# Expert rounds of two half tiles of 64 slots, with the second half's weights copied to a fixed place

**Profiler page.** The page is one execution under the profiler, slowest core; times in us unless marked ns, Lnnn a source line. Parts: engine busy times, 40 slices in busy tenths (PEclk is TensorE's granted clock), DMA queues, the critical chain, the costliest instruction groups (busy, mean ns, idle before and its releaser), DMA issues. The chain is left out here.

```text
span 1539.7 us, 20687 instructions
## 1 busy us (share of the span) xinstructions
PE 1370.8 (89%) x7461; PEld 798.2 (52%) x7462; DVE 817.5 (53%) x1728; ACT 443.4 (29%) x963; POOL 241.9 (16%) x405
## 2 busy tenths in 40 slices
PE   3899996988989899999959998999991699999995
PEld 2555553666734466666636666554441444444542
DVE  0422222896677788989965555334246334444443
ACT  3221111232255466766135555001111000000000
POOL 0000002003010011111100000000000234555553
PEclk8899998998989999999989999999995699999998
DMA  8500005763031422421050000643227389886762
GB/s 323 184 3 5 32 29 143 222 202 53 11 86 48 153 75 81 133 71 57 30 200 1 2 1 2 206 138 113 92 89 254 103 271 322 283 306 225 268 225 82
DMA packets 141420, 197.23 MB, mean 128 GB/s; under 512 B 31958, under 2 KB 107670, under 8 KB 141110
## 3 DMA queue, kind: packets, MB, share of 16 engines
q1 hardware_dynamic: 120092, 151.43, 30.2%
q0 software_dynamic: 17760, 41.42, 7.8%
q10 hardware_dynamic: 3482, 3.23, 0.8%
HBM read 159.23 MB, written 53.42 MB: 138 GB/s over the span
## 5 line engine op out<-in xcount | busy, mean ns | idle before, releaser
L2281 PE MATMUL ps<-ex_wgu,ex_xT 128*128 x416 | 184.5, 597 | 1.3 <-ACT ex_xT L2319 0.8
L1391 DVE TENSOR_SCALAR_CACHE_REDUCE tk_eq<-sc,tk_cand 128x512 bf16<-128x512 f32 (+4 forms) x155 | 146.8, 1007 | 0.0
L2281 PEld LDWEIGHTS ps<-ex_wgu,ex_xT 128*128 128x128 f32 x416 | 77.5, 191 | 89.9 <-issue 89.9
L1325 PE MATMUL ps<-zT,gt_w 128*128 128x352 f32 (+1 forms) x384 | 120.9, 468 | 0.0
L1797 PE MATMUL ps<-hT,mergedT 128*128 128x512 f32 (+1 forms) x288 | 118.6, 594 | 1.7 <-PEq L1692 1.7
L1325 PE MATMUL ps<-hT,gt_w 128*128 128x352 f32 (+1 forms) x336 | 105.8, 468 | 0.0
L1325 PEld LDWEIGHTS ps<-zT,gt_w 128*128 128x128 f32 x384 | 73.0, 190 | 44.0
L2301 PE MATMUL ps<-ex_wd,ex_hidT 128*128 x208 | 93.6, 593 | 0.7 <-DVE ex_hidT L2354 0.7
L1354 ACT ACTIVATE mask<-sc,tk_cand 128x384 bf16<-128x384 f32 (+1 forms) x62 | 82.3, 1329 | 15.0 <-DVE tk_cand L1407 15.0
L1325 PEld LDWEIGHTS ps<-hT,gt_w 128*128 128x128 f32 x336 | 63.8, 190 | 38.5
L1797 PEld LDWEIGHTS ps<-hT,mergedT 128*128 128x128 f32 (+1 forms) x288 | 50.3, 184 | 64.4 <-issue 64.1
(11 more groups left out here) (481 smaller groups left out, 2263.3 us busy)
## 6 DMA issues: line engine op xcount, KB each, us to landing
ex_wgu<-in_w_gate SPq DMA_DIRECT2D x16, 1024.0 KB, 6.1
ex_wgu<-in_w_up SPq DMA_DIRECT2D x16, 1024.0 KB, 11.5
ex_wd<-in_w_down SPq DMA_DIRECT2D x16, 1024.0 KB, 7.0
sp_ada_w<-in_w_ada SPq DMA_DIRECT2D x9, 1024.0 KB
merge_left_dram<-qiT SPq DMA_DIRECT2D x8, 544.0 KB, 6.3
mg_gb<-gate_b_dram SPq DMA_DIRECT2D x8, 544.0 KB, 4.0
mergedT<-merge_left_dram SPq DMA_DIRECT2D x8, 544.0 KB, 5.0
u<-in_w_ada SPq DMA_DIRECT2D x2, 2048.0 KB, 13.3
```

The source lines that it names most:

```text
L1325: i = nc.tensor.matmul(m.ps[:, seq % 8, 0:n], lhs, rhs[:, k, lo:lo + n], start=k == 0, stop=k == nk - 1)
L1391: return v.tensor_scalar(junk[j], m.sc[0:r, c:c + w], scalar, 0.0, op, ALU.add, accum_out=cnt[0:r, j:j + 1])
L2281: j = nc.tensor.matmul(m.ps[:, 2 + b, :], xT[:, b, k, :], wgu[:, bass.ds(at, 1), k, :].rearrange("p o n -> p (o n)"), start=k == 0, stop=k ...
```

**Old kernel.**

- median of 3 runs: 1544.67 us (1540.17 to 1546.98)
- the profiled execution, its span: 1539.7 us
- TensorE matmuls (PE) busy over the span: 1370.8 us, 89%
- VectorE / ScalarE / GpSimd busy: 53% / 29% / 16%
- gate and up matmuls, records: 416, in 26 rounds of 16
- first gate and up matmul: 1218.0 us
- landing of a gate load / the up load behind it / a down load, 1 MB each: 6.1 / 11.5 / 7.0 us after issue

**Task.**

```python
def hier_moe(h, w_rg, b_rg, w_re, b_re, w_gate, w_up, w_down):
    ...
    g_idx = jnp.argmax(g_logits, axis=-1)
    ...
    top_v, top_i = lax.top_k(e_in, TOP_K_IN_GROUP)
    top_w = jax.nn.softmax(top_v, axis=-1) * g_w
    eid = g_idx[:, None] * EXPERTS_PER_GROUP + top_i
    combine = jnp.sum(jax.nn.one_hot(eid, N_EXPERTS, dtype=f32) * top_w[..., None], axis=1)
    hid = jax.nn.silu(jnp.einsum('nd,edf->nef', t, w_gate)) * jnp.einsum('nd,edf->nef', t, w_up)
    out = jnp.einsum('nef,efd->nd', hid * combine[..., None].astype(hid.dtype), w_down)
    return out.reshape(shp)
```

**Modification.** An expert's slots are padded to 64. A round has two halves, each with an expert of its own: its matmuls are two, one for each 64 columns of the array, which write partitions 0 to 63 and 64 to 127 of the same PSUM bank. The first half's weights are read from the ring at a place in a register; ScalarE copies the second half's from the ring to one of two fixed buffers, for gate and up two rounds ahead. ScalarE waits for the loads itself; SyncE no longer counts them for TensorE. An expert is done with the round that holds its last half.

```diff
-MAXT = (2 * NT + NE * P) // P
+SLOTS = P // 2
+MAXT = -(-((2 * NT + NE * SLOTS) // SLOTS) // 2)
...
-                step(ts(exi[:, 0, :], base[:, TILES, :], P - 1.0, None, ALU.add))
-                step(ts(exi[:, 1, :], exi[:, 0, :], 7, None, ALU.logical_shift_right))
+                step(ts(exi[:, 0, :], base[:, TILES, :], SLOTS - 1.0, None, ALU.add))
+                step(ts(exi[:, 1, :], exi[:, 0, :], 6, None, ALU.logical_shift_right))
...
+                step(v.scalar_tensor_tensor(m.half_place[:, :], te[:, 1, :], -float(RING), te[:, 0, :], ALU.mult, ALU.add))
...
+                step(ts(m.loads_needed[:, :, :], need[:, :, :], 16.0, None, ALU.mult))
+                step(ts(exi[:, 0, :], done, 1.0, None, ALU.add))
+                step(ts(m.expert_done[:, :], exi[:, 0, :], 1, None, ALU.logical_shift_right))
+                step(ts(exi[:, 1, :], done, 3.0, None, ALU.add))
+                step(ts(m.loops[:, 0:1], exi[:, 1, NE - 1:NE], 2, None, ALU.logical_shift_right))
...
-                weights_here(0)
                 for e in range(RING, NE):
-                    weights_here(e - RING + 1)
                     used = sp.value_load(m.expert_done[0:1, e - RING:e - RING + 1], min_val=1, max_val=MAXT)
...
-                    pe.wait_ge(here, ready)
+                    pe.wait_ge(wgc, n + 1)
...
                     for k in range(KD):
-                        j = nc.tensor.matmul(m.ps[:, 2 + b, :], xT[:, b, k, :],
-                                             wgu[:, bass.ds(at, 1), k, :].rearrange("p o n -> p (o n)"),
-                                             start=k == 0, stop=k == KD - 1)
+                        for x in range(2):
+                            half = slice(SLOTS * x, SLOTS * (x + 1))
+                            weights = wgu2[b][:, k, :] if x else wgu[:, bass.ds(at, 1), k, :].rearrange("p o n -> p (o n)")
+                            j = nc.tensor.matmul(m.ps[half, 2 + b, :], xT[:, b, k, half], weights,
+                                                 start=k == 0, stop=k == KD - 1)
...
+                    pe.wait_ge(wdc, n + 1)
...
+                            for x in range(2):
+                                half = slice(SLOTS * x, SLOTS * (x + 1))
+                                cols = slice(512 * c, 512 * (c + 1))
+                                weights = wd2[b][:, f, cols] if x else wd[:, bass.ds(at, 1), f, cols].rearrange("p o n -> p (o n)")
+                                j = nc.tensor.matmul(m.ps[half, 4 + c, :], hidT[:, b, f, half], weights,
+                                                     start=f == 0, stop=f == 1)
...
+                def second_gate_up(i, b):
+                    n = 2 * i + b
+                    at, loads = second(n), needed(n)
+                    for x in range(RING):
+                        act.wait_ge(m.gu_loaded[x], loads[x] * 2)
+                    wait(act, gp, n - 1)
+                    nc.scalar.copy(wgu2[b], wgu[:, bass.ds(at, 1), :, :].rearrange("p o k n -> p (o k) n")).then_inc(wgc, 1)
...
                 def body(i):
                     for b in range(2):
                         silu(i, b)
+                        second_down(i, b)
                         xts(i + 1, b)
+                        second_gate_up(i + 1, b)
```

More of the change, by code:

```diff
@@ L1937, in load_gate_up @@
         engine.dma_start(m.wgu[:, e % RING, :, FD * j:FD * (j + 1)],
-                         x.rearrange("o (k p) n -> p (o k) n", p=P)).then_inc(m.wl[e % RING], 16)
+                         x.rearrange("o (k p) n -> p (o k) n", p=P)).then_inc(m.gu_loaded[e % RING], 16)
 def load_down(engine, m, A, e):
     x = expert_at(e)
-    engine.dma_start(m.wd[:, e % RING, :, :], A.w_down[x:x + 1].rearrange("o (k p) n -> p (o k) n", p=P)).then_inc(m.wl[e % RING], 16)
+    engine.dma_start(m.wd[:, e % RING, :, :], A.w_down[x:x + 1].rearrange("o (k p) n -> p (o k) n", p=P)).then_inc(m.dn_loaded[e % RING], 16)
 def routing(nc, m, A):
@@ L1960, in routing @@
         exi = sb("rt_experts_int", [P, 2, NE], I32)
-        te = sb("rt_te", [P, 4, MAXT])
-        cmp = sb("rt_cmp", [P, MAXT, NE])
+        te = sb("rt_te", [P, 2, 2 * MAXT + 4])
+        cmp = sb("rt_cmp", [P, 2 * MAXT + 4, NE])
         iota = sb("rt_iota", [P, P], I32)
@@ L1970, in routing @@
         code = sb("rt_code", [P, MAXT])
+        need = sb("rt_need", [P, RING, MAXT + 2])
         io, chain, ex1, ex2, ea, mr, pp, oh, tp = (m.sem("rt_" + n) for n in (
@@ L2065, in _ @@
                 step(tt(start, done, tiles, ALU.subtract))
-                step(ts(start, start, float(P), None, ALU.mult))
+                step(ts(start, start, float(SLOTS), None, ALU.mult))
                 step(tt(tot[:, :, :], base[:, 0:TILES, :], bc(start, 1, TILES), ALU.add))
@@ L2083, in _ @@
                 tt(place[:, :, :], bc(iota[:, :], 1, 2 * TILES), bc(at[:, 0, :], 2, P), ALU.is_equal).then_inc(oh, 1)
-                step(tt(cmp[:, :, :], bc(iota[:, 0:MAXT], 2, NE), bc(done, 1, MAXT), ALU.is_ge))
+                step(tt(cmp[:, :, :], bc(iota[:, 0:2 * MAXT + 4], 2, NE), bc(done, 1, 2 * MAXT + 4), ALU.is_ge))
                 step(v.tensor_reduce(te[:, 0, :], cmp[:, :, :], AX.X, ALU.add))
@@ L2090, in _ @@
                 step(ts(te[:, 1, :], te[:, 1, :], -ROUND, None, ALU.add))
[L2091 to L2095, removed]
+                step(v.scalar_tensor_tensor(m.half_place[:, :], te[:, 1, :], -float(RING), te[:, 0, :], ALU.mult, ALU.add))
+                second = te[:, 0, :].rearrange("p (n x) -> p n x", x=2)[:, :, 1]
+                step(tt(need[:, :, :], bc(second, 1, RING), bc(iota[:, 0:RING], 2, MAXT + 2), ALU.subtract))
+                step(ts(need[:, :, :], need[:, :, :], RING - 1.0, 1.0 / RING, ALU.add, ALU.mult))
+                step(ts(need[:, :, :], need[:, :, :], ROUND, None, ALU.add))
+                step(ts(need[:, :, :], need[:, :, :], -ROUND, 1.0, ALU.add, ALU.max))
+                step(ts(m.loads_needed[:, :, :], need[:, :, :], 16.0, None, ALU.mult))
[3 more added lines that the diff above has]
+                step(ts(m.loops[:, 0:1], exi[:, 1, NE - 1:NE], 2, None, ALU.logical_shift_right))
                 step(ts(m.loops[:, 1:2], m.loops[:, 0:1], -1.0, None, ALU.add))
@@ L2129, in experts @@
         gate = flat(m.hT)[:, 2 * D:4 * D].rearrange("p (b n) -> p b n", b=2)
+        wgu2 = [a.rearrange("p (k n) -> p k n", k=KD) for a in (flat(m.hT)[:, 4 * D:8 * D], flat(m.zT)[:, 0:4 * D])]
+        wd2 = [a.rearrange("p (k n) -> p k n", k=2) for a in (flat(m.qiT)[:, 0:2 * D], flat(m.attnT)[:, 2 * D:4 * D])]
         xg = sb("ex_x", [P, 2, D])
@@ L2137, in experts @@
         gl, al, ys = ([m.sem(f"ex_{n}{i}") for i in range(2)] for n in ("x_gathered", "sum_gathered", "y_stored"))
-        ic, wc, rc, tp, xed, xea, gp, slr, hr, htp, htc, dn, gr, yg, yr, here = (m.sem("ex_" + n) for n in (
+        ic, wc, rc, tp, xed, xea, gp, slr, hr, htp, htc, dn, gr, yg, yr = (m.sem("ex_" + n) for n in (
             "index_copied", "weight_copied", "row_copied", "x_transposed", "xT_by_dve", "xT_by_act", "gate_up_psum", "silu_ready",
-            "hid_ready", "hid_transposed", "hidT_ready", "down_psum", "gate_rows_ready", "y_gated", "y_added", "weights_here"))
+            "hid_ready", "hid_transposed", "hidT_ready", "down_psum", "gate_rows_ready", "y_gated", "y_added"))
+        wgc, wdc = m.sem("ex_second_gate_up_copied"), m.sem("ex_second_down_copied")
         idle_set, all_done, sample_stored, dg = (m.sem("ex_" + n) for n in (
@@ L2175, in _ @@
             def _(sp):
-                def weights_here(e):
-                    sp.wait_ge(m.wl[e % RING], 48 * (e // RING + 1))
-                    sp.sem_inc(here, 1)
-                weights_here(0)
                 for e in range(RING, NE):
-                    weights_here(e - RING + 1)
                     used = sp.value_load(m.expert_done[0:1, e - RING:e - RING + 1], min_val=1, max_val=MAXT)
@@ L2187, in _ @@
                     load_down(sp, m, A, e)
-                for e in range(NE - RING + 1, NE):
-                    weights_here(e)
                 sp.wait_ge(all_done, 1)
@@ L2269, in place @@
                 def place(n):
-                    return pe.value_load(m.tile_place[0:1, bass.ds(n, 1)], min_val=0, max_val=RING - 1)
+                    return pe.value_load(m.half_place[0:1, bass.ds(2 * n, 1)], min_val=0, max_val=RING - 1)
                 def gate_up(i, b):
@@ L2274, in gate_up @@
                     at = place(n)
-                    ready = pe.value_load(m.tile_ready[0:1, bass.ds(n, 1)], min_val=1, max_val=NE)
-                    pe.wait_ge(here, ready)
+                    pe.wait_ge(wgc, n + 1)
                     pe.wait_ge(xed, n + 1)
@@ L2300, in down @@
                         for f in range(2):
-                            j = nc.tensor.matmul(m.ps[:, 4 + c, :], hidT[:, b, f, :],
-                                                 wd[:, bass.ds(at, 1), f, 512 * c:512 * (c + 1)].rearrange("p o n -> p (o n)"),
```

(28 more changed lines are left out.)

**After the run.** The kernel now needs 0.87% less time.

The changed kernel takes 1530.07 us (median of 4 runs, 1525.49 to 1532.2) against 1542.52 us before (4 runs). The ratio is 0.9913, with a 95% interval of 0.9892 to 0.9933: faster by 0.9%, about 12.5 us, where 33 us were forecast. The time lies within the forecast range.

A forecast was written before the change was run, and what follows sets the result against it. TensorE was taken to bound the expert stage, busy 99.82 us of 100. Fewer rounds (-46 us), shape switches (+3) and waits for weights (+10) summed to -33 us: 1512 us, between 1494 and 1538.

The forecast's parts named there:

- the step on waits for weights: Expert stage: TensorE waits some 3 to 6 us where neighbouring experts have two halves each; 10 us for all waits.
- Rounds: Expert stage: padding to 64 slots gives 22 rounds, not 26, near 11.4 us each; four fewer give 46 us.
- Paired matmuls: Expert-stage rounds: two 64-column matmuls replace each matmul and run side by side at no cost, as in the attention stage.
- The feared factor of 1.27: Expert-stage rival: pairs overlap incompletely, 24 records take 1.27 times as long, 13.9 us a round, about 1564 us; slower 0.10.
- Switching tile shapes: Expert-stage rounds: switching tile shapes adds perhaps 0.15 us a round, an estimate; 3 us in all.
- ScalarE's copies: Expert stage: copies of 3.4 and 1.8 us plus 1.0 us other work, 6.2 of an 11.4 us round: no bound.

The follow-up runs named there:

- without reloads: Loads of experts 3 to 15 left out: of the kernel after, 1498.01 us (0.9714 to before); of the kernel before, as control, 1539.2 us (0.9969).
- the copy one round ahead: Kernel after with ScalarE's gate and up copy behind the SiLU, one round ahead of use instead of two: 1529.42 us, ratio 0.9913 to before.

**Why the prediction was right in direction and too large in size.**

The main cause of the small gain: four rounds fewer gave 40 us, and loads of expert weights that came too late for the shorter schedule took 30 us back. They were late because the ring, the three places (slots) that hold experts' weights, frees a slot too late once two experts share a round. With a fourth slot, in space that was free, the kernel took 1502.6 us, a ratio of 0.9719 to before; with the loads behind the first three experts left out altogether it took 1498.0 us, 0.9714. The direction was right, and the measured 1530.07 us lie in the forecast range of 1494 to 1538 us; the 33 us were not reached mainly because of the step on waits for weights, which failed.

- Rounds. Forecast were 22 rounds in place of 26, at 11.4 us: 46 us. It was 22 rounds, and a round before took 11.39 us. Right.
- Paired matmuls. Forecast was that two matmuls of 64 columns, each half of the array with its own expert, run side by side for the price of one. They do: the two start within 10 ns and the next pair follows after 0.43 us. The feared factor of 1.27, which would have made the kernel slower, did not appear (with 24 records of 0.43 us it would have made 14.2 us a round, not the 13.9 us forecast). The Trainium skill, in "TensorE: Matmul & The Clock Gate", section "Part 3: Packing small matmuls — row/col tiling", says that matmuls on different tiles of the array run at once, with about 4 ns added for each further tile. The trace agrees, with starts 0 to 10 ns apart, in fp32 with 512 columns and tiles of 64 columns. One reading behind the forecast was too favourable: it set 61 ns for a half-width record against 130 to 138 ns for a full-width one, which are busy times divided by counts. From start to start the eight full-width transposes of the kernel before, from 1414.39 to 1415.26 us, stood at most 0.87 / 8 us = 109 ns apart. So the row showed a pair at 122 ns against 109 ns, and the pairs of 512 columns did better than that.
- Switching tile shapes. Forecast were 0.15 us a round, 3 us in all, an estimate for which no row was given. A round went from 11.39 to 11.69 us, so 22 rounds cost 6.6 us, twice the forecast. The trace has most of it at the two changes of shape in a round: from the last half-width pair to the hidden transposes 0.53 us pass (1332.88 to 1333.41 us), where a pair takes 0.43 us, and from the eight transposes of inputs to the first pair 1.00 us (1333.69 to 1334.69 us), where it was 0.87 us before. In "TensorEngine Tiling (Array Packing)", section "Key Properties", the Trainium skill says that a change of the tiling mode drains TensorE. The 0.10 and 0.13 us fit that, though no run tested it.
- ScalarE's copies. Forecast were 3.4 and 1.8 us and no bound; measured were 3.6 and 1.9 us, and without reloads the rounds ran at 11.70 us with the copies in them. Right that they set no bound, but by far less than forecast: 6.2 us of a round were counted, and ScalarE's start of the copies was left out. In the kernel after, from 1322 to 1470 us, ScalarE was busy 82.7 us of 148, stood 56.0 us ahead of copies without a wait that the profile shows (4.4 us a round), and waited for TensorE only 5.4 us, 0.4 us a round.
- Waits for weights. This step failed: "I take 10 us for all such waits", at 3 to 6 us each. The mechanism was named, a copy that waits for a load in front of the next SiLU, but its size was taken from a load's 11.5 us alone. The loss measured 30.2 us, all between rounds 1 and 5: 25.3 us of idle TensorE and 4.9 us of matmuls at a lower clock, a cost that the forecast did not have. The forecast counted on the slot being freed "at most a round or so before" the copy, and in fact the copy's turn came before the slot was free. Round 3, counted from 0, already needed the fifth expert, whose slot the second expert held until round 2. ScalarE reached the copy at 1246.7 us, the load was issued at 1257.6 us, and the copy began at 1267.8 us. TensorE waited 15.7 us there and 7.9 us two rounds later; its granted clock was 0.83 of full speed between 1246 and 1310 us, and 1.00 between 1320 and 1490 us, where it did not wait. The forecast should have compared the time at which a slot comes free with the time at which its next tenant is needed, on the new schedule.

What it was not. Moving ScalarE's copy behind the SiLU, so that it no longer blocked it, left the time at 1529.4 us. Issuing gate and up loads ahead of down loads gave 1523.1 us: the queue's order is worth perhaps 7 us, and the intervals of the two ratios overlap (0.9867, 0.9834 to 0.9901, against 0.9913, 0.9892 to 0.9933). Bandwidth was not the main limit either: with a ring of four the same stretch moved 336 GB/s, against 237. Around the second wait alone, from 1286.68 to 1308.19 us, the transfers' share was 0.99, so the bunched loads may have lengthened that one.

The sum, by the time from the first to the last transposes of hidden units: 289.5 us before, 275.9 us after, 13.6 us less. Without reloads they are 285.6 and 245.7 us. So the rounds, with the switches of shape in them, gave 39.9 us. The loads cost 3.9 us before and 30.2 us after, 26.3 us more, and 39.9 - 26.3 = 13.6 us is what was left.

What stays open: what the two remedies, the queue's order and the deeper ring, would give together, which wasn't tried. The ring of four also moved tiles to other addresses and loads one expert fewer during the rounds; neither effect was separated. Its rounds that wait for nothing take 11.69 us, as those with a ring of three do, so what it gained it gained in the waits.

**What to carry to other kernels.**

When a change makes rounds fewer or packs two jobs into one, the time that a prefetch of a given depth covers shrinks with it. For each slot, set the time at which its old tenant is done against the time at which the new one is first read, copies ahead of use included, and count a load's latency from there. An average over the stage (rounds per expert, GB/s) hides this, since two or three small jobs in a row decide. And leaving the loads out of both kernels is a quick way to split a gain from the wait that eats it.

**What the runs showed of the hardware that was not expected.**

- Two fp32 matmuls of 512 columns on the two column halves of the array, reading different weights from SBUF, keep the full rate: one pair in 0.43 us. A ring of four kept TensorE busy 63.38 us of 64 with ScalarE copying 24 KB per partition a round and the transfers at a share of 0.95 (1246 to 1310 us).
- With the copy one round ahead, the first matmul record after a wait of 15.3 us took 1.11 us, against 0.59 us at full clock: the granted clock was 0.50 from 1270 to 1272 us, the lower of the two levels (1.2 GHz and 2.4 GHz).
- ScalarE mostly took 1.9 to 2.5 us between the end of one instruction and the start of the next copy where the profile shows nothing that held it ("issue"). Four register loads and the waits on semaphores that use them stand there in the kernel; that they are the cause was not tested. No time was lost by it here, but it took most of ScalarE's room: 0.4 us a round were left.
